# Attention with scores and weighings in alternating array halves, and rope and turns of the next tile placed among a tile's softmax groups

### Which function is being tuned?

```python
q = rope(rms_norm(q.reshape(bsz, s, N_HEADS, HEAD_DIM), q_norm), pos)
k = rope(rms_norm(k.reshape(bsz, s, N_KV_HEADS, HEAD_DIM), k_norm), pos)
...
s = einsum('...qkgd,...skd->...kgqs', q, k) * (HEAD_DIM ** -0.5)
s = where(valid, s, NEG)
m = maximum(max(s, axis=-1), sink)
p = exp(s - m[..., None])
denom = sum(p, axis=-1) + exp(sink - m)
o = einsum('...kgqs,...skd->...qkgd', p / denom[..., None], v)
```

### What does the change do?

- `qT` and `kband` get 128 partitions. Even heads lie on partitions 0 to 63 and odd heads on 64 to 127: q is turned in 8 blocks of 128 columns, and `rope` writes each key head twice side by side into `qk`, so that 4 more blocks give k in both halves. `score` then alternates between rows 0-63 and rows 64-127 of the array, with outputs in different banks of `psS`.
- `weigh` is called once for two groups. V (64 columns) becomes the stationary operand and `PT` the moving one, 512 columns; the two groups alternate between column halves of the array, outputs on partitions 0-63 and 64-127 of `psO`. The result is already turned. `PT` and `psO` have two buffers.
- The division comes before: `normalise` is called for each group and multiplies S (128x1024) by the reciprocal. `attn` and its turn are gone; ScalarE moves `psO` to `attnT` in four pieces of 64x256 for two groups (`move_attn`).
- Rope, turn and move of q and k of tile i+1 are placed in step i, between the groups: `turn_q`, `turn_k`, `move_q`, `move_k`. The order of all streams' steps but GpSimd's and SP's is new. There are seven turns a tile instead of nine.
- The hardware loop is written out.
- The last store of k skips the second copy.

The diff, cut to its core:

```diff
-        qT = m.sb("qT", [HD, NH, P])
-        kband = m.sb("kband", [HD, NKV, 2, P])
+        qT = m.sb("qT", [P, NH // 2, P])
+        kband = m.sb("kband", [P, NKV, 2, P])
-        psO = m.ps("psO", [P, NH, HD])
+        psO = [m.ps(f"psO{b}", [P, GRP, P]) for b in range(2)]
...
+            def move_attn(i, pair):
+                act.wait_ge(pv_done, PAIRS * i + pair + 1)
+                for c in range(2):
+                    g = 2 * pair + c
+                    for par in range(2):
+                        nc.scalar.activation(attnT[par * HD:(par + 1) * HD, 2 * g:2 * g + 2, tile_cols(i)],
+                                             psO[pair][c * HD:(c + 1) * HD, 2 * par:2 * par + 2, :], ACT.Copy).then_inc(attn_moved, 1)
...
             def step(i, rows1, rows2, rows3):        # ScalarE
                 if rows2:
                     move_h(i + 2, rows2)
+                exp_group(i, 0)
+                if rows3:
+                    square_x(i + 3, rows3)
+                exp_group(i, 1)
+                move_probs(i, 0)
                 if rows2:
                     move_qkv(i + 2, 0, rows2)
+                exp_group(i, 2)
+                move_probs(i, 1)
+                exp_group(i, 3)
+                if rows1 == P:
+                    move_q(i + 1)
+                move_attn(i, 0)
                 if rows2:
+                    move_qkv(i + 2, 1, rows2)
+                move_probs(i, 2)
+                if rows1 == P:
+                    move_k(i + 1)
+                move_probs(i, 3)
+                if rows2:
+                    move_qkv(i + 2, 2, rows2)
                     square_qk(i + 2, rows2)
+                move_attn(i, 1)
...
+            def normalise(i, g):
+                n = NKV * i + g
+                hs = slice(g * GRP, (g + 1) * GRP)
+                dve.wait_ge(exps, (GRP + 1) * (n + 1))
+                nc.vector.tensor_tensor(den[:, hs], rsum[:, hs], es[:, hs], ALU.add).then_inc(den_step, 1)
+                dve.wait_ge(den_step, 2 * n + 1)
+                nc.vector.reciprocal(rden[:, hs], den[:, hs]).then_inc(den_step, 1)
+                dve.wait_ge(den_step, 2 * n + 2)
+                nc.vector.tensor_tensor(S[g % 2][:], S[g % 2][:], bc(rden[:, hs].unsqueeze(2), [P, GRP, 2 * P]), ALU.mult).then_inc(probs, 1)
...
             def step(i, rows1, rows2, rows3):        # VectorE
+                soft_group(i, 0)
                 sum_squares(i + 1, rows1)
+                soft_group(i, 1)
                 norm_heads(i + 1, rows1)
-                soft_group(i, 0)
-                soft_group(i, 1)
+                normalise(i, 0)
+                rope(i + 1, rows1, qk if rows1 == P else qk_s)
                 soft_group(i, 2)
+                normalise(i, 1)
+                soft_group(i, 3)
+                normalise(i, 2)
                 if rows3:
                     make_h(i + 3, rows3)
-                soft_group(i, 3)
-                rope(i + 1, rows1, qk if rows1 == P else qk_s)
-                normalise(i)
+                normalise(i, 3)
...
             def score(i, g):
...
-                for j in range(GRP):
-                    mm = nc.tensor.matmul(psS[:, j, :], qT[:, g * GRP + j, :], kband[:, g, :, :].rearrange("p b n -> p (b n)"), start=True, stop=True)
+                for a in range(GRP // 2):
+                    for b in range(2):
+                        half = slice(b * HD, (b + 1) * HD)
+                        mm = nc.tensor.matmul(psS[:, 2 * b + a, :], qT[half, 2 * g + a, :], kband[half, g, :, :].rearrange("p b n -> p (b n)"), start=True, stop=True)
...
-                for j in range(GRP):
-                    for b in range(2):
-                        mm = nc.tensor.matmul(psO[:, g * GRP + j, :], PT[:, j, b, :], vband[:, b, g * HD:(g + 1) * HD],
+                for b in range(2):
+                    for c in range(2):
+                        g = 2 * pair + c
+                        mm = nc.tensor.matmul(psO[pair][c * HD:(c + 1) * HD], vband[:, b, g * HD:(g + 1) * HD], PT[c][:, :, b, :],
                                               start=(b == 0), stop=(b == 1))
...
             def step(i, rows1, rows2, rows3):        # TensorE
...
+                score(i, 0)
                 if rows2:
                     turn_h(i + 2, rows2)
                 fill(1)
+                score(i, 1)
                 fill(2)
+                turn_probs(i, 0)
+                score(i, 2)
                 fill(2)
                 turn_probs(i, 1)
                 fill(1)
                 score(i, 3)
+                weigh(i, 0)
+                fill(1)
+                if rows1 == P:
+                    turn_q(i + 1)
                 fill(1)
                 turn_probs(i, 2)
+                if rows1 == P:
+                    turn_k(i + 1)
+                fill(2)
                 turn_probs(i, 3)
+                fill(2)
+                weigh(i, 1)
```

More of the change, by code:

```diff
@@ L271, in qkv_attn_stage, with later, use_k, steps @@
         qkv_read, v_kept = s("qkv_read"), s("v_kept")
-        UT = 9
+        UT = 7
         LAST = NT - 1
-        def later(i, n=1):
-            return not isinstance(i, int) or i >= n
+        PAIRS = NKV // 2
+        def later(i):
+            return i >= 1
         def use_h(i):
-            return i + 1 if isinstance(i, int) and i < 2 else 2 + UT * (i - 2) + 1
+            return i + 1 if i < 2 else 5 + UT * (i - 2)
         def use_q(i):
-            return 2 + UT * i + (0 if isinstance(i, int) and i == LAST else 1)
+            return 3 if i == 0 else 4 + UT * (i - 1) + 4
+        def use_k(i):
+            return 4 if i == 0 else 4 + UT * (i - 1) + 6
         def use_probs(i, g):
[L292 to L299, removed]
+            return 4 + UT * i + (1 + g if i == LAST else (2, 3, 5, 7)[g])
+        def steps(step):
+            for i in range(NT - 2):
+                step(i, P, P, NS if i == NT - 3 else P)
             step(NT - 2, P, NS, None)
@@ L389, in exp_group @@
                 act.wait_ge(max_ready, NKV * i + g + 1)
+                if g == 0 and later(i):
+                    act.wait_ge(den_step, 2 * NKV * i)
                 for j in range(GRP):
@@ L539, in rope @@
                 if later(i):
-                    dve.wait_ge(psT_full, 2 + UT * (i - 1) + 4)
-                nc.vector.tensor_tensor(out[r, :], sq[r, :], rot[r, :], ALU.add).then_inc(roped, 1)
+                    dve.wait_ge(psT_full, use_k(i - 1))
+                if rows == NS:
+                    nc.vector.tensor_tensor(out[r, :], sq[r, :], rot[r, :], ALU.add).then_inc(roped, 1)
+                else:
+                    QW = NH * HD
+                    twice = lambda x: bc(x[r, QW:QKW].rearrange("p (g e) -> p g e", e=HD).unsqueeze(2), [rows, NKV, 2, HD])
+                    st.did(nc.vector.tensor_tensor(out[r, 0:QW], sq[r, 0:QW], rot[r, 0:QW], ALU.add))
+                    nc.vector.tensor_tensor(out[r, QW:].rearrange("p (g c e) -> p g c e", c=2, e=HD), twice(sq), twice(rot), ALU.add).then_inc(roped, 1)
             def soft_group(i, g):
@@ L600, in turn @@
             def turn(srcs, use, width=P, rows=P):
-                if not (isinstance(use, int) and use == 1):
-                    hold(pe, psT_free, use - 1)
+                if use > 1:
+                    pe.wait_ge(psT_free, use - 1)
                 for j, src in enumerate(srcs):
@@ L657, in _ @@
                     project(i, q, P)
+            turn_q(0)
+            turn_k(0)
             def step(i, rows1, rows2, rows3):
-                u = use_q(i)
                 parts = iter(range(12))
```

109 lines of the change are left out of this document (42 added, 67 removed).

### Where does the old version spend its time?

The page is one execution under the profiler, slowest core; times in us unless marked ns, Lnnn a source line. Parts: engine busy times, 40 slices in busy tenths (PEclk is TensorE's granted clock), DMA queues, the critical chain, the costliest instruction groups (busy, mean ns, idle before and its releaser), DMA issues.

```text
span 4349.0 us, 46432 instructions
## 1 busy us (share of the span) xinstructions
PE 3174.4 (73%) x16782; PEld 1621.7 (37%) x16782; DVE 2529.1 (58%) x6357; ACT 520.1 (12%) x1541; POOL 1107.7 (25%) x1191
## 2 busy tenths in 40 slices
PE   5788868999998866666666666666666666666655
PEld 1455548999996342212222212222222222211111
DVE  1344443222332287777777777777777777767765
ACT  1233321111200110000000000000000000000000
POOL 0111120000000013333333333333333333333332
PEclk8888857999999988888888888888888888878887
DMA  8000011212236439999999999999999999989998
GB/s 323 17 11 10 2 52 40 69 62 65 69 119 234 168 126 419 415 413 412 414 410 413 414 412 415 411 414 412 415 413 413 414 412 410 411 364 415 411 415 354
DMA packets 202686, 1259.92 MB, mean 290 GB/s; under 512 B 27279, under 2 KB 38271, under 8 KB 65343
## 3 DMA queue, kind: packets, MB, share of 16 engines
q0 software_dynamic: 152064, 1107.36, 62.1%
q1 hardware_dynamic: 50426, 150.04, 9.8%
HBM read 1226.42 MB, written 32.93 MB: 290 GB/s over the span
## 4 chain that ended last, share of the span: by engine, by line
DMA 28%; PE 21%; issue 7%; DVE 5%; POOL 4%; ACT 0%; DVEq 0%; SPq 0%; POOLq 0%; ACTq 0%
DMA rows<-in_uv,ids 27%; PE acc_peer L1690 11%; PE ps_h_spread L1678 8%; POOL rows L1557 4%; DVE rows L1735 2%; PE ps_query L1635 1%; DMA h2T_now<-h2T_d 1%; PE ps_scores L1655 0%; DVE dots L1735 0%; PE ps_query L1643 0%; ACT qT_p L1568 0%; DMA sub_keys<-in_subkT 0%; DVE picked L1816 0%; DVE pick L1813 0%; DVE pick L1810 0%
## 5 line engine op out<-in xcount | busy, mean ns | idle before, releaser
L1735 DVE CUSTOM_DVE_ANT_0 rows<-rows,ps_h_spread 128x1024 f32<-128x1024 f32 x1056 | 1279.8, 1220 | 653.8 <-DMA rows<-in_uv,ids 328.6
L1557 POOL DMA_INDIRECT rows<-in_uv,ids x1056 | 996.4, 944 | 1824.7 <-PE acc_peer L1690 1477.6
L1678 PE MATMUL ps_h_spread<-h_now,ident 32*128 32x512 f32 x4224 | 731.4, 767 | 896.0 <-DVE dots L1735 883.0
L1690 PE MATMUL acc_peer<-rows,coef_spread 128*32 128x512 f32 x4224 | 775.1, 873 | 1.7 <-DVE coef_spread L1752 1.7
L1678 PEld LDWEIGHTS ps_h_spread<-h_now,ident 32*128 32x128 f32 x4224 | 186.8, 207 | 1223.5 <-DVE dots L1735 1143.6
L1690 PEld LDWEIGHTS acc_peer<-rows,coef_spread 128*32 128x32 f32 x4224 | 143.4, 143 | 597.6 <-issue 485.4
L1635 PE MATMUL ps_query<-wide,h2T_now 128*128 128x256 f32 (+1 forms) x1152 | 328.2, 414 | 27.5 <-DMA sub_keys<-in_subkT 14.1
L906 PE MATMUL conv_bank<-hi_part,w_hi 128*128 128x352 f32 x960 | 310.6, 324 | 3.2 <-DVE w_lo L899 3.2
L1635 PEld LDWEIGHTS ps_query<-wide,h2T_now 128*128 128x128 f32 (+1 forms) x1152 | 205.6, 195 | 277.5 <-issue 239.3
L906 PE MATMUL conv_bank<-h_lo,w_hi 128*128 128x352 f32 x960 | 308.5, 321 | 0.0
L906 PE MATMUL conv_bank<-hi_part,w_lo 128*128 128x352 f32 x960 | 308.2, 321 | 0.0
(11 more groups left out here) (209 smaller groups left out, 3408.8 us busy)
## 6 DMA issues: line engine op xcount, KB each, us to landing
w_raw<-in_w_units SPq DMA_DIRECT2D x56, 512.0 KB, 3.6
rows<-in_uv,ids POOLq DMA_INDIRECT x1056
wide<-in_w_ada SPq DMA_DIRECT2D x6, 2048.0 KB, 16.0
w_ada<-in_w_ada SPq DMA_DIRECT2D x6, 2048.0 KB, 17.5
gates_d<-gate_tanh SPq DMA_DIRECT2D x16, 528.0 KB, 2.7
gate<-gates_d SPq DMA_DIRECT2D x16, 528.0 KB, 3.8
w_qkv<-in_w_qkv SPq DMA_DIRECT2D x3, 2048.0 KB, 18.7
merged_d<-merged SPq DMA_DIRECT2D x8, 528.0 KB, 5.2
```

What stands on the lines that cost most here:

```text
L1557: nc.gpsimd.indirect_dma_start(ring[r][:], None, d["uv"], bass.IndirectOffsetOnAxis(ap=idsT[t % 2][:, n:n + 1], axis=0)).then_inc(landed[r ...
L1678: mm = nc.tensor.matmul(psB[g % 2][:, c * HALF:(c + 1) * HALF], bc(ident[at:at + NS, col:col + 1], [NS, P]), h2[t % 2][at:at + NS, c * HAL ...
L1690: mm = nc.tensor.matmul(acc[NS * i:NS * i + NS, c * HALF:(c + 1) * HALF], spread[q % 4][:, i, :], ring[(G * q + i) % R][:, D + c * HALF:D ...
L1735: nc.vector.tensor_tensor_reduce(ring[r][:, 0:D], ring[r][:, 0:D], psB[g % 2][:], 1.0, 0.0, ALU.mult, ALU.add, a[q % 2][:, i:i + 1]).then_ ...
```

### How fast was the old version?

| | |
|---|---|
| median of 3 runs | 4347.45 us (4346.41 to 4350.1) |
| the profiled execution | 4350.88 us |
| its span | 4349.0 us |
| TensorE busy | 3174.4 us (73%) |
| VectorE busy | 2529.1 us (58%) |
| ScalarE busy | 520.1 us (12%) |
| GpSimd busy | 1107.7 us (25%) |

### What happened to the run time?

The kernel now needs 1.5% less time.

| | before | after |
|---|---|---|
| median of the runs | 4348.77 us (4 runs) | **4283.53 us** (4283.35 to 4284.33, 4 runs) |
| span of the profiled execution | 4349.0 us | 4281.5 us |
| attention stage ends at | 613.3 us | 547.6 us |
| one tile of it, from one first score to the next, mean of seven | 54.8 us | 48.0 us |

The ratio is 0.9849, with a 95% interval of 0.9832 to 0.9866: the change makes the kernel 65 us faster. It was forecast at 4312, with a range down to 4290, so it gained 29 us more than forecast and 6.5 more than the range allowed. The stage that was changed gives 65.7 of the 67.5 us by which the two spans differ: its first score starts 13.2 us earlier (168.8 us instead of 182.0), the seven steps between first scores give 47.4, and the last tile 5.1. (The 55.7 us of the earlier trace rows go from one division to the next and so take in more of the slow last tile.)

The account below looks back on a forecast made before the run. Bound: TensorE in each tile's dense half, a serial chain through all engines in its tail. Start 167.3 + 2, seven tiles of 52.0 and a 44.4 us last tile end the stage at 577.7, gaining 35.6: 4312 us, range 4290 to 4338.

Parts of the forecast that it names:

- The bound: Whole kernel: stages run one after another, so the attention stage's gain, 35.6 us, moves the kernel's end equally.
- rival F: Attention stage: overlap was already complete or the saving is eaten where the stage ends, 4347 us; chance 0.06.
- TensorE's work: Per attention tile: array halves run together, scores 1.06 us, weighings 1.72, full-clock work from 43.1 to 34 us.
- rival C: Scores and weighings: array halves take turns, calls cost 1.92 and 3.44 us, kernel 4334 to 4353 us; chance 0.10.
- The new wait: Before the first turn of probabilities: VectorE's queue idles TensorE from 9.6 to 15.7 us of the tile.
- The bare period: One attention tile without a clock fall on the path: 49.5 us laid out, 49.3 taken for overlapping ScalarE moves.
- The clock: Wait before k's turn: one excursion of 5.3 us at half clock per tile, costing 2.7 us, making 52.0 us.
- The range: Whole kernel: 4290 to 4338 us, given 0.84.
- rival B: Attention tile: no clock excursion on the path, period 49.3 us, gain 54.5, kernel 4293 us; chance 0.17.
- The last tile: End of the attention stage: no fills, half clock, 44.4 us from its first score to the stage's end.
- What would show it: Trace signs: scores about 1.2 us, weighings 1.9, TensorE idle about 6 and 2 us; a period under 49 disproves the layout.
- The rule on PSUM Bottleneck: Attention tile: emptying PSUM may bound once TensorE is faster; the tile could not fall below VectorE's total, 32.2 us.

Follow-up runs that it names:

- the one-half run: Changed kernel with all scores on array rows 0 to 63 and all weighings on columns 0 to 63: 4336.9 us, ratio 0.9973.
- the kernel with one copy ahead of its tiles: Changed kernel with one ScalarE copy of about 1 us ahead of the first move of q: 4302.95 us, ratio 0.9895.
- the new order on VectorE and ScalarE: Changed kernel with softmax group 2 and normalise 1 ahead of rope, normalise 0 before norm_heads, and ScalarE's third probability move earlier: 4254.4 us, ratio 0.9788.
- the projection dealt into the waits: Kernel with reordered VectorE and ScalarE, its twelve projection parts dealt 1, 3, 3, 1, 1, 1, 1, 1: 4220.9 us, ratio 0.9703.
- the kernel with two copies: Changed kernel with two ScalarE copies, about 2 us, ahead of the first move of q: 4289.98 us, ratio 0.9868.
- the placing's 14 us: Changed kernel with rope, turns and moves of the next tile's q and k put back at the tile's end: 4297.6 us, ratio 0.9875.
- the two kernels with filled waits: Reordered kernel with projection parts dealt into TensorE's waits, the second also with score 1 ahead of the first part: 4220.9 and 4215.8 us.
- the kernel without alternation: Changed kernel with products of one array half issued next to each other, for scores and weighings: 4287.8 us, ratio 0.9856.

### Why was the prediction wrong?

- **The bound, right.** The stage's end moved by 65.7 us, the span by 67.5; rival F falls. Of the 30.1 us by which the stage's end was missed, the seven tiles are 28, the last tile 1.7 and the start 0.5.
- **TensorE's work, right.** Scores 1.07 us where I took 1.06, weighings 1.87 where I took 1.72 (without the changes of array shape around them). The four-fold strips of the earlier trace rows were a good witness for halves; rival C falls, and the one-half run gives the period of it: 54.6, where I had 53.9.
- **The new wait, right.** I had TensorE idle before the first turn of probabilities until 15.7 us of the tile, held by VectorE's queue; it was 15.0. The second turn came at 24.4 instead of 25.7, k's at 37.7 after 1.95 us of idle instead of 39.3 after 2.3. VectorE's total was 30.0 us, where I had 32.2.
- **The bare period, mis-sized.** 49.3 against 47.9, 7 x 1.4 = 10 us, of which the long first step takes back 1. The term is VectorE's queue up to the second turn of probabilities, 1.2 us too long: norm_heads started at 9.6 us of the tile and not at 9.97 (0.35), it and the first normalise were 0.15 shorter, rope 0.4, the third softmax group with the second normalise 0.3. A part of this is that each instruction was given its full length and a gap, while on a full queue some start 0.08 us before the last one ends: ten of the 41 that follow another in a tile do, and most others leave 0.035 us between. These rows of the changed kernel show it: the product that starts at 327.24 lasts 1.22 us and the next starts at 328.38.

```profile
323.09 2.30 DVE L553 TENSOR_TENSOR sq<-qkv,rsh 128x1280 f32<-128x1280 f32 x1
...
327.24 1.22 DVE L612 TENSOR_TENSOR S<-S,rden 128x1024 f32<-128x1024 f32 x1
328.38 0.82 DVE L565 TENSOR_TENSOR rot<-sq,sin 128x640 f32<-128x640 f32 x1
```

- **The clock, the failed step.** "The 2.3 us gap ... is longer than the waits before the fall in the earlier trace rows ... I charge one excursion" put 7 x 2.7 = 19 us on the path. In the changed kernel the granted clock was 1.00 in that wait in all seven tiles; the only half clock on the path of the seven was at the first score. The mechanism exists: a tile with falls at the second turn and at k's costs 51.2 us and not 47.9, 3.3 more, and the kernel with one copy ahead of its tiles has four such steps and takes 4303 us, which is inside the range of my forecast. What I had not seen is that one wait of a given length falls on either side, and that tiles of equal length tend to repeat the same outcome. In the trace of before every tile's tail held several waits, so it showed only the fall. So this term failed for this kernel partly by luck of where its waits lay; a certain fall in every tile was wrong as a rule.
- **The range.** Its low end was the case without a fall, at the bare period without any error of its own (4293, then 4290). Both errors went one way, and rival B, 0.17, is what happened, 10 us further down. The bare period needed an end below: an error of 0.035 us in each of some 40 VectorE instructions is enough for the 1.4 us.
- **The last tile** took 42.7 us from its first score to the stage's end, where I had 44.4; the first score started at 168.8 us, where I had 169.3.
- **What would show it.** "A period under 49 us ... would prove the layout wrong" was too strict a sign: the layout's order of waits held, and only its lengths were 1.4 us too long.

The rule on PSUM Bottleneck (the Trainium skill, TensorEngine Tiling) bore out in part: VectorE's queue did set the first 24 us of a tile, but VectorE was busy only 30.0 of 47.9 us, and the order of its queue, not its total, was what held TensorE. With the same VectorE work, the new order on VectorE and ScalarE took 4.8 us from the tile (47.9 to 43.1) and the projection dealt into the waits 3.8 more (to 39.3).

Of the rule under HAM oscillation (the Trainium skill, TensorE: Matmul & The Clock Gate), which I read as gaps that bring the clock down in every turn of a loop, the traces bear out the long wait before the first turn of probabilities: the clock fell in it or within 0.6 us of its end in every full tile that had it. The page says it of gaps that are long enough, and my sentence left that out. At the waits of 1.3 to 2.9 us the fall came in some turns and not in others.

What stays open: why the kernel with two copies is 6.5 us slower than the changed one although none of its full tiles had a fall on the path. Its first score starts 3.0 us later, its first step is 49.3 us against 48.9, and its stage ends 3.4 us later; the remaining 3 us are within the spread of its own runs, of which only one was profiled. How much of a shift turns quiet tiles into long ones wasn't measured either. And the part of the placing's 14 us that is clock and not order wasn't separated.

### What carries over to other kernels?

When an engine's work is shortened, lay out the queues of all engines with the new lengths: the next wait can be named and timed (here within 1.1 us), and it says where other work (here the projection's parts) should be dealt. Give each wait a second question, what follows it: if the clock falls in it and the work behind it is on the path, the fall is paid, and if another queue covers that work it is free. A wait after which the clock sometimes falls is worth 0 or some microseconds in every turn of a loop of constant length, so a measured gain can hang on when the loop happens to start; in the two kernels with filled waits the clock stayed at full speed in all full tiles behind the first.

### What did the runs show of the hardware that was not expected?

- Two halves of the array run together to nearly the full factor of two also in f32: 8 score instructions in 1.07 us against 1.92 in one half, 8 weighing instructions in 1.87 against 3.58. The order in which the kernel writes the products of one call made no difference.
- The granted clock stayed at 1.00 through idle times of 1.5 and 2.0 us in all full tiles of the changed kernel, and fell at the end of the same 1.95 us wait in four of seven steps of the kernel with one copy ahead of them. It stayed up at four of six waits of 2.9 us. At waits of 5 us or more it fell in each full tile that has one, but not always in the wait: in the long tiles it stayed at 1.00 through 5.0 us of idle and fell 0.4 us later.
- Executions of one kernel can then differ by more than usual: 4279.1 to 4291.6 us in four runs of the kernel without alternation and 4285.3 to 4299.3 in four with the turns last, against 4283.4 to 4284.3 in four of the changed kernel.
